# Two mixers of a transformer-like program: every second weight remainder from the eighth to the 34th moves from VectorE to GpSimd

## The diff under test

From the list of split blocks the numbers 7, 9, ... 33 (14 of 66) are skipped by VectorE in both mixers. GpSimd subtracts them, in order, after its memsets, each when ScalarE's count of high parts says that its high part is there, and counts them on a semaphore of its own. TensorE waits on that semaphore for these blocks and on the old one, with a smaller count, for the others.

```diff
--- before.py
+++ after.py
@@ -283,8 +283,9 @@
 class Blocks:
 
 
-    def __init__(self, env, pe, first, slots=None):
+    def __init__(self, env, pe, first, slots=None, pool=()):
         self.env, self.pe, self.first, self.n, self.unreleased, self.splits = env, pe, first, 0, 0, 0
+        self.pool = pool
         self.slots = slots or env["w_hi"]
 
     def next(self):
@@ -301,8 +302,12 @@
 
         slot, part = (self.first + self.n) % RING, self.splits % len(self.slots)
         self.n += 1
+        of_pool = sum(i in self.pool for i in range(self.splits + 1))
+        if self.splits in self.pool:
+            self.pe.wait_ge(self.env["sem"]("blocks_lo_parts_of_pool_written"), of_pool)
+        else:
+            self.pe.wait_ge(self.env["sem"]("blocks_lo_parts_written"), self.splits + 1 - of_pool)
         self.splits += 1
-        self.pe.wait_ge(self.env["sem"]("blocks_lo_parts_written"), self.splits)
         return (self.slots[part].rearrange("p (k n) -> p k n", k=k),
                 self.env["ring_lo"][:, slot, :].rearrange("p (k n) -> p k n", k=k))
 
@@ -345,8 +350,9 @@
 class LoParts:
 
 
-    def __init__(self, env, v, first, blocks, section=None, slots=None):
+    def __init__(self, env, v, first, blocks, section=None, slots=None, skip=()):
         self.slots = slots or env["w_hi"]
+        self.skip = skip
         self.env, self.v, self.first, self.blocks, self.n = env, v, first, blocks, 0
         self.hi_done = env["sem"]("blocks_hi_parts_written", section)
         self.done = env["sem"]("blocks_lo_parts_written", section)
@@ -355,13 +361,16 @@
 
         env, v = self.env, self.v
         for i in range(self.n, min(count, len(self.blocks))):
+            self.n = i + 1
+            if i in self.skip:
+                continue
             slot = (self.first + self.blocks[i]) % RING
             v.wait_ge(self.hi_done, i + 1)
             v.tensor_tensor(env["ring_lo"][:, slot, :], env["ring"][:, slot, :], self.slots[i % len(self.slots)].bitcast(F32),
                             ALU.subtract).then_inc(self.done, 1)
-            self.n = i + 1
-
-
+
+
+POOL_PARTS = range(7, 34, 2)
 MIX_SPLIT = [n for n in range(74) if n not in (42, 43, 44, 45, 60, 61, 64, 65)]
 SEC_SPLIT = [*range(11), 15, 16, 21, 22, *range(23, 47), *range(55, 63)]
 
@@ -473,9 +482,14 @@
             g.memset(KR, 0.0).then_inc(*done("pool"))
         g.memset(BK, 0.0).then_inc(*done("pool"))
         g.memset(u[:, :, 0:PAD], 0.0).then_inc(*done("pool", "zeroed"))
+        for i in POOL_PARTS:
+            slot = (first + MIX_SPLIT[i]) % RING
+            g.wait_ge(env["sem"]("blocks_hi_parts_written"), i + 1)
+            g.tensor_tensor(env["ring_lo"][:, slot, :], env["ring"][:, slot, :], env["w_hi"][i % len(env["w_hi"])].bitcast(F32),
+                            ALU.subtract).then_inc(env["sem"]("blocks_lo_parts_of_pool_written"), 1)
 
     def tensor(pe):
-        blocks = Blocks(env, pe, first)
+        blocks = Blocks(env, pe, first, pool=POOL_PARTS)
 
         def project(bank, j, name=None):
 
@@ -1063,7 +1077,7 @@
         MUL, ADD, SUB, MAX = ALU.mult, ALU.add, ALU.subtract, ALU.max
 
 
-        lo = LoParts(env, v, first, MIX_SPLIT)
+        lo = LoParts(env, v, first, MIX_SPLIT, skip=POOL_PARTS)
 
         def h_part(name, hi_name, q):
```

## What the kernel has to compute

```python
p = h @ w_in[l]                        # h: 256 x 1024, w_in: 1024 x 3328
gate_b = sigmoid(h @ w_gate[l, b])     # four branches, 1024 x 1024 each
x = x + merged @ w_out[l]              # 1024 x 1024
```

## Where the time went without the edit

| | |
|---|---|
| time, median of 3 runs | 1711.96 us (1711.75 to 1712.21) |
| profiled execution | 1712.29 us, its span 1710.3 us |
| TensorE busy over the span | 1582.5 us (93%) |
| VectorE busy | 1135.5 us (66%) |
| ScalarE busy | 824.2 us (48%) |
| GpSimd busy | 11.0 us (1%) |
| remainders of weights on VectorE, whole span | 359 of 1222 ns, 433.1 us |
| VectorE busy in the stretch 80 to 100 us | 18.77 of 20 us |
| VectorE busy in the stretch 140 to 160 us | 18.94 of 20 us |
| TensorE busy in the same two stretches | 19.89 and 20.00 of 20 us |

### Profiler output for the unedited kernel

The page is one execution under the profiler, slowest core; times in us unless marked ns, Lnnn a source line. Parts: engine busy times, 40 slices in busy tenths (PEclk is TensorE's granted clock), DMA queues, the critical chain, the costliest instruction groups (busy, mean ns, idle before and its releaser), DMA issues. The chain is left out here.

```text
span 1710.3 us, 24960 instructions
## 1 busy us (share of the span) xinstructions
PE 1582.5 (93%) x10076; PEld 1374.7 (80%) x10076; DVE 1135.5 (66%) x1640; ACT 824.2 (48%) x1087; POOL 11.0 (1%) x12
## 2 busy tenths in 40 slices
PE   7989989989999898998997899999999969988998
PEld 6788979879999878898987767777777749976677
DVE  6699564655555669956465698888888845256634
ACT  4643335344444464333533576777777734344322
POOL 1000000000000000000000000000000000000000
PEclk9999999999999899999998799999999978789999
DMA  7432222335555343222233199999999954412221
GB/s 283 141 112 88 85 99 87 112 136 185 186 188 191 131 136 112 87 87 99 87 111 123 50 344 346 339 343 340 342 367 336 340 170 160 148 62 75 75 73 75
DMA packets 82053, 292.98 MB, mean 171 GB/s; under 512 B 9095, under 2 KB 11647, under 8 KB 81679
## 3 DMA queue, kind: packets, MB, share of 16 engines
q1 hardware_dynamic: 81791, 290.10, 48.6%
q10 hardware_dynamic: 144, 1.24, 0.2%
HBM read 290.22 MB, written 1.08 MB: 170 GB/s over the span
## 5 line engine op out<-in xcount | busy, mean ns | idle before, releaser
L360 DVE TENSOR_TENSOR ring_lo<-ring,weights_hi 128x1024 fp32r<-128x1024 f32 x359 | 433.1, 1222 | 263.8 <-ACT weights_hi L340 261.2
L267 PE MATMUL bank_P<-h_hi,weights_hi 128*128 128x256 f32 x1584 | 475.8, 300 | 38.6 <-DVE h_lo L1058 18.9
L340 ACT ACTIVATE weights_hi<-ring 128x1024 fp32r<-128x1024 f32 x359 | 371.9, 1055 | 224.1 <-PE bank_P L269 187.1
L269 PE MATMUL bank_P<-h_hi,ring_lo 128*128 128x256 f32 x1584 | 459.1, 290 | 0.0
L268 PE MATMUL bank_P<-h_lo,weights_hi 128*128 128x256 f32 x1584 | 458.6, 290 | 0.0
L267 PEld LDWEIGHTS bank_P<-h_hi,weights_hi 128*128 128x128 f32 x1584 | 312.4, 197 | 55.4 <-issue 26.8
L269 PEld LDWEIGHTS bank_P<-h_hi,ring_lo 128*128 128x128 f32 x1584 | 316.9, 200 | 0.0
L268 PEld LDWEIGHTS bank_P<-h_lo,weights_hi 128*128 128x128 f32 x1584 | 313.2, 198 | 1.7 <-issue 1.0
L268 PE MATMUL bank_P<-ring_lo,gathered_hi 128*96 128x512 f32 (+1 forms) x384 | 143.9, 375 | 0.0
L360 DVE TENSOR_TENSOR ring_lo<-ring,tokens_hi 128x1024 fp32r<-128x1024 f32 x76 | 90.4, 1216 | 2.3 <-ACT tokens_hi L340 2.3
L360 DVE TENSOR_TENSOR ring_lo<-ring,tokens_lo 128x1024 fp32r<-128x1024 f32 x74 | 88.2, 1217 | 2.3 <-ACT tokens_lo L340 2.3
(11 more groups left out here) (458 smaller groups left out, 2622.2 us busy)
## 6 DMA issues: line engine op xcount, KB each, us to landing
ring<-stream SPq DMA_DIRECT2D x541, 512.0 KB, 4.4
cst<-consts SPq DMA_DIRECT2D x1, 1712.0 KB, 10.3
arena<-params ACTq DMA_DIRECT2D x1, 1211.0 KB, 7.5
arena<-x SPq DMA_DIRECT2D x1, 1024.0 KB, 5.1
arena<-bias_vec SPq DMA_DIRECT2D x8, 128.0 KB
out<-arena SPq DMA_DIRECT2D x2, 512.0 KB
arena<-params SPq DMA_DIRECT2D x2, 256.0 KB, 7.1
arena<-bias_vec SPq DMA_DIRECT2D x8, 64.0 KB
```

The lines of the kernel that those rows point to most:

```text
L267: pe.matmul(out, hi, x_hi, start=start, stop=False, skip_group_check=True)
L269: return pe.matmul(out, lo, x_hi, start=False, stop=stop, skip_group_check=True)
L340: a.activation(self.slots[i % len(self.slots)], env["ring"][:, slot, :], ACT.Copy)\
L360: v.tensor_tensor(env["ring_lo"][:, slot, :], env["ring"][:, slot, :], self.slots[i % len(self.slots)].bitcast(F32), ALU.subtract).then_in ...
```

## Expected

TensorE was taken as busiest, with VectorE setting some of its waits. About 2 us, 1 to 2 us and 1.2 us made 4 us a mixer, 8 us in all, 1720 us; predicted 1719 us, between 1702 and 1727.

## Timing with the edit

New time over old: 1.006, so slower.

The kernel with the change takes 1722.47 us (median of 4 runs, 1720.19 to 1723.19), the kernel before beside it 1711.86 us: ratio 1.006, 95% interval 1.0043 to 1.0078, so slower by about 10.6 us. The forecast was 1719 us.

A forecast was written before the change was run, and what follows sets the result against it.

The forecast's parts named there:

- The hold-up: VectorE's two-SBUF-operand work: each moved remainder blocks it 2.4 us instead of 1.23, about 1.2 us worse for some six a mixer.
- GpSimd's time: One remainder subtracted on GpSimd: estimated 2.4 us, from the memset rate for two inputs and an output taken in turn.
- The remainders after the reciprocals: In each mixer, TensorE waits about 2 us longer at the remainders behind VectorE's reciprocals.
- Remainder 17: Hardly any slack: VectorE sat idle until its high part came, so GpSimd ends it 1.2 us later and TensorE waits.
- The gram stage: At its end in each mixer, TensorE waits 1 to 2 us longer for VectorE.
- The other side: Engines run side by side, both 2.6 us waits vanish, only remainder 17 costs: 4 to 5 us less a mixer, 1702 us.
- The sum: TensorE's added waits after reciprocals, at gram end and for remainder 17: 4 us a mixer, 8 us in all, 1720 us.

## Review

### Why the prediction was right, and where it was not

**The main cause.** GpSimd's subtractions read SBUF, and while one runs VectorE's instructions with two SBUF operands wait for it. With the 14 remainders a mixer done by nobody, the kernel took 1698.29 us, 14.1 us less than before, and VectorE was busy for 1103.6 us (1135.5 before). Done by GpSimd, they left it busy for 1134.6 us, so it was held for 31 us, 1.1 us for each of the 28; TensorE stood idle 10.5 us longer than before in the stretches of the two mixers where 24 of the 28 run, and the kernel took 1722.47 us. With every remainder on VectorE and 14 subtractions a mixer on GpSimd that nobody needs, it took 1754.80 us; with memsets of the same length in their place, 1711.22 us, no change. The Trainium skill (SBUF — State Buffer, Who interferes with whom) says that a VectorE instruction with two SBUF inputs contends with a GpSimd instruction that reads SBUF, not with one that only writes it; both halves agree with these runs.

**The hold-up (right).** The prediction said that a moved remainder holds VectorE 2.4 us where it took 1.23, 1.2 us worse for some six of them a mixer: 12 of 2.4 us are 29 us in both, and VectorE was held for 31. The trace shows it: a remainder beside GpSimd took 2.48 us in place of 1.23, eight tap products of the convolution 6.11 us in place of 4.12. The price depends on what VectorE does meanwhile: copies from PSUM (2.50 us) and the reciprocal (3.35 us) took as long as before, and so did a product of 128x512 that reads one operand from PSUM and one from SBUF and ran wholly beside a subtraction of GpSimd (0.69 us).

**GpSimd's time (right).** 2.4 us was estimated from the memset's rate times three; the median of the 28 is 2.40 us, 2.36 undisturbed. The Trainium skill's figure (GPSIMD Engine Reference, Performance versus the Vector engine; 4.5 us for 2,048 elements, which gives about 2.2 us as an estimate) is a little under that.

**TensorE's clock (not in the prediction).** In the kernel before, TensorE's granted clock was at its lower level, 1.2 GHz, from 107.7 to 111.1 us and from 165.7 to 172.6 us, each time around the end of a wait of 2.6 us for VectorE. With the 14 remainders done by nobody these waits were 1.5 and 0.6 us and the clock stayed at its upper level, 2.4 GHz, from 59.8 to 223.7 us. Here the waits cost twice. Over the same two stretches TensorE's idle time fell by 5.5 us and its busy time, for the same work, by 8.9 us. A wait didn't always have this price: with the change, one of 2.5 us at 108.7 us was followed by the upper level. These are single profiles; two kernels of equal time, the one before and the one with idle memsets, differ by 2.1 us of TensorE's busy time in the second mixer, so less than that says nothing.

**The remainders after the reciprocals (not borne out).** The prediction let TensorE wait about 2 us a mixer longer there. The three waits there, 0.79, 2.62 and 1.64 us before, were 1.15, 2.47 and 1.64 us with the change, 0.2 us more together. Another remainder, ahead of the second reciprocal, was waited for 1.0 us longer; all together the first mixer's waits for VectorE's remainders grew from 5.6 to 6.8 us.

**Remainder 17 (wait right, price wrong).** The prediction added 1.2 us a mixer because GpSimd ends this remainder later and TensorE waits. The wait is there, 1.2 us. But with this remainder alone put back on VectorE the kernel took 1726.84 us (ratio to before 1.0084, with the change 1.006). TensorE's idle time didn't grow: over the two stretches it was 2.5 us shorter. Its busy time grew by 7.8 us for the same work: the clock fell to its lower level at 94.6 and at 111.7 us, around the ends of waits of 2.0 and 3.0 us, where with the change it stayed at the upper one. Putting 17 back beside 29 and 31 showed the clock fall at the same two places. A wait at one place isn't a price by itself where taking it away makes others longer.

**The gram stage (right size, wrong place).** One to two microseconds more were expected at its end. What came was a wait of 2.2 us in its middle, while the wait of 2.6 us at its end became two shorter ones: TensorE needs a PSUM bank that VectorE reads after the fourth gram product, and the holds for 29 and 31 both lie before that, while the relief of 31 (VectorE no longer subtracts it) lies behind it. With 29 and 31 put back on VectorE the kernel took 1717.41 us (ratio 1.0035), and the wait in the middle was gone; one of 3.0 us stood at the end, and in the first mixer TensorE's idle time was 0.6 us longer than with the change and its busy time 3.4 us shorter. So how much of that gain is the wait and how much the clock isn't shown.

**The other side (too small).** With the engines side by side and the waits of 2.6 us gone, 1702 us was given, 10 us of gain. Leaving the 14 out measured 14.1 us, but the waits only shrank, to 1.5 and 0.6 us; most of the gain was the clock. The net of 10.6 us is about 24 us that GpSimd's subtractions cost (1722.47 us against 1698.29), less this relief of 14.

**The sum (partly luck).** 4 us of waiting a mixer were predicted, and TensorE's idle time grew by 4.0 us in the first and 6.5 us in the second, but not at the places named. Its busy time fell by 3.0 us in the two, and about 3 us were added elsewhere, so that 1719 us came close to 1722.47 us partly by terms that cancel.

**What stays open.** In the two profiles the delay grows by 3.7 us in the first mixer's work up to the end of the inverse (ScalarE's copy at 29.23 us comes 1.16 us later, the one at 194.90 us 4.81 us later) and by 4.1 us in the second's (601.33 us: 4.97, 739.21 us: 9.02). The other 3.1 us of 10.9 grow where GpSimd computes nothing, 1.2 us of it before its first subtraction, with the same mean granted clock over the first 40 us (0.91). Whether the change causes that can't be said from single profiles: runs of one kernel differ by 3 us here and by up to 8 us in the experiments.

### What to carry to other kernels

Before elementwise work goes to an idle GpSimd, count the operands: two engines that both read their inputs from SBUF take turns, so the move is a loan at 2.4 us for 1.2, and by these timelines it costs VectorE nothing only where VectorE then waits, copies from PSUM, has one of its two operands there, or runs a reciprocal. Compare the busy time of the relieved engine before and after: when it has not fallen although its instructions have, it is being held. And test with idle work: the same instruction with nobody waiting for it, beside one of the same length that only writes, separates "it is late" from "it is in the way" in two runs. When TensorE's waits change, compare its busy time and its granted clock too: where nobody did the 14 subtractions, the clock gave back more (8.9 us) than the waits (5.5 us).

### What was not expected

A multiply and add with scalars and one SBUF input (128x512) was held as well: 2.61 us in place of 0.42, at 65.72 us in the timeline after, while the reciprocal of the same shape was not (3.35 us). One input doesn't make a VectorE instruction safe beside GpSimd. Such an instruction was held a little even in the run with idle memsets, where one of them ran until 620.63 us. The line of the kernel before, then of that run:

```profile
65.39 0.42 DVE L1060 TENSOR_SCALAR arena<-arena 128x512 f32<-128x512 f32 x1
```

```profile
620.20 0.72 DVE L1066 TENSOR_SCALAR arena<-arena 128x512 f32<-128x512 f32 x1
```

The loss is far larger when VectorE keeps its work: 42 us for 28 idle subtractions, 1.5 us each.
